# A hybrid decoder step on one core: output gathers issued first, gates by tanh, expert weights in 4 KB rows, unused slots left out

### What does this kernel compute?

```python
    merged = jax.nn.sigmoid(g_s) * y_ssd + jax.nn.sigmoid(g_a) * y_att
...
def routed_experts(xf, expert, gate, w_gate, w_up, w_down):
...
    yb = lax.map(expert_mlp, (xb, block_e)).reshape(-1, D_MODEL)   # (silu(x Wg) * (x Wu)) Wd, Wg/Wu 1024x512, Wd 512x1024
    contrib = yb[dest].astype(jnp.float32) * gate.reshape(-1)[order][:, None]
    return jax.ops.segment_sum(contrib, tok_sorted, num_segments=t).astype(xf.dtype)
...
    x = x + hier_moe(...)        # then the final RMSNorm of x is the output
```

### Which lines change?

Four parts, all in this diff.
- Output: 18 row buffers instead of 4, every gather is issued before the first root, and VectorE adds four tiles ahead.
- Gates: tanh(x/2) on ScalarE, then 0.5x+0.5 in one VectorE instruction.
- Expert weights: contraction rows are dealt to partitions so that a descriptor covers 4 KB (two rows of gate or up, one of down) instead of 8 KB; the token rows and the routing weights follow that order, and the product `own_h` is no longer strided.
- Slots: unused slots hold the index 65536, which the gather leaves out by its bounds check; the result rows are scattered by GpSimd, again without the unused ones, instead of stored whole. All indices come by one load. All 48 blocks of `moe_rows` are set to zero by one store on ScalarE's queue at the start of the projections. VectorE forms the whole remainder, and ScalarE copies the result rows.

```diff
@@ project
+            pool.memset(zero[:, :], 0.0).then_inc(zero_made, 1)     # first thing on GpSimd
-            for b in range(NMORE):
-                pool.dma_start(e.y_rows[(NBASE + b) * P:(NBASE + b + 1) * P, :], zero[:, :]).then_inc(zero_stored, 16)
-            pool.wait_ge(zero_stored, 16 * NMORE)
...
+            act.wait_ge(zero_made, 1)
+            act.dma_start(e.y_rows.rearrange("(b p) d -> p b d", p=P), bc(zero[:, :].unsqueeze(1), [P, NBASE + NMORE, D])).then_inc(zero_stored, 16)
@@ ssd_chunks
-                    act.activation(go[:, b], ps[:, 7, 0:NW], ACT.Exp, scale=-1.0).then_inc(s["gate_exp"], 1)
+                    act.activation(go[:, b], ps[:, 7, 0:NW], ACT.Tanh, scale=0.5).then_inc(s["gate_tanh"], 1)
...
-                    dve.tensor_scalar(go[:, part % 2], go[:, part % 2], 1.0, None, ALU.add)
-                    dve.drain()
-                    dve.reciprocal(go[:, part % 2], go[:, part % 2]).then_inc(s["gate_out"], 1)
+                    dve.tensor_scalar(go[:, part % 2], go[:, part % 2], 0.5, 0.5, ALU.mult, ALU.add).then_inc(s["gate_out"], 1)
@@ expert_piece
-        return w.rearrange("o (p k) c -> p (o k) c", k=KD)[:, 4 * part:4 * part + 4, :]
-    return w.rearrange("o (p k) c -> p (o k) c", k=KE)[:, 2 * part:2 * part + 2, :]
+        return w.rearrange("o (k p j) c -> p (o k) (j c)", p=P, j=2)[:, 2 * part:2 * part + 2, :]
+    return w.rearrange("o (k p) c -> p (o k) c", p=P)[:, 2 * part:2 * part + 2, :]
@@ expert_blocks
-                def load_index(n, b):
-                    sp.dma_start(idx[b][:, :], e.slot_tok[bass.ds(n * P, P), :]).then_inc(idx_ready[b], 16)
+                sp.dma_start(idx[:, :], e.slot_tok[0:count * P, :].rearrange("(n p) o -> p (n o)", p=P),
+                             allow_slow_non_contiguous=True).then_inc(idx_ready, 16)
...
-                    pool.indirect_dma_start(xg[b][:, :], None, e.xm_rows, bass.IndirectOffsetOnAxis(ap=idx[b][:, 0:1], axis=0)).then_inc(x_ready[b], 16)
-                def low(g, r, q):
-                    pool.wait_ge(s["w_high"], g + 1)
-                    take_low(pool, w[q][:, 0, DVE_SHARE:], raw[:, r, DVE_SHARE:], w[q][:, 1, DVE_SHARE:]).then_inc(s["low_pool"], 1)
+                    pool.tensor_copy(idx_now[b][:, :], idx[:, bass.ds(n, 1)])
+                    pool.drain()
+                    pool.indirect_dma_start(xg[b][:, :], None, e.xm_rows, bass.IndirectOffsetOnAxis(ap=idx_now[b][:, 0:1], axis=0),
+                                            bounds_check=TP - 1, oob_is_err=False).then_inc(x_ready[b], 16)
+                def scatter(n, b):
+                    pool.wait_ge(s["y_ready"], n + 2)
+                    pool.tensor_copy(dst_now[b][:, :], dst[:, bass.ds(n, 1)])
+                    pool.drain()
+                    pool.indirect_dma_start(e.y_rows, bass.IndirectOffsetOnAxis(ap=dst_now[b][:, 0:1], axis=0), y[:, b], None,
+                                            bounds_check=count * P - 1, oob_is_err=False).then_inc(stored[b], 16)
...
-                def out(n, b):
-                    act.wait_ge(s["y_ready"], n + 2)
-                    act.dma_start(e.y_rows[bass.ds(n * P, P), :], y[:, b]).then_inc(stored[b], 16)
+                def rows(n, b, m, done):
+                    act.wait_ge(s["used"], done)
+                    if not (isinstance(m, int) and m == 0):
+                        act.wait_ge(stored[b], m * 16)
+                    act.activation(y[:, b].rearrange("p (h c) -> p h c", h=2), ps[:, 5:7, :], ACT.Copy).then_inc(s["y_ready"], 1)
...
-                    take_low(dve, w[q][:, 0, 0:DVE_SHARE], raw[:, r, 0:DVE_SHARE], w[q][:, 1, 0:DVE_SHARE]).then_inc(s["low_dve"], 1)
+                    take_low(dve, w[q][:, 0, :], raw[:, r, :], w[q][:, 1, :]).then_inc(s["w_low"], 1)
...
-                    dve.tensor_tensor(h[:, :].rearrange("p (k c) -> p c k", k=KE), act_g[:, :].rearrange("p (c k) -> p c k", k=KE),
-                                      ps[:, 3, :].rearrange("p (c k) -> p c k", k=KE), ALU.mult).then_inc(s["h_ready"], 1)
+                    dve.tensor_tensor(h[:, :], act_g[:, :], ps[:, 3, :], ALU.mult).then_inc(s["h_ready"], 1)
@@ output
+            for t in range(TILES):
+                for i in range(2):
+                    pool.indirect_dma_start(y[i][t][0:rows(t), :], None, e.y_rows,
+                                            bass.IndirectOffsetOnAxis(ap=e.dest[0:rows(t), i, t:t + 1], axis=0)).then_inc(row_ready[i][t], 16)
+            for t in range(TILES):
+                pool.wait_ge(s["meaned"], t + 1)
+                pool.tensor_tensor(rs[0:rows(t), t:t + 1], ss[0:rows(t), t:t + 1], e.mhalf[0:rows(t), 0:1], ALU.pow).then_inc(s["rooted"], 1)
...
-            add(0)
+            AHEAD = 4
+            for t in range(AHEAD):
+                add(t)
             for t in range(TILES):
                 mean(t)
-                if t + 1 < TILES:
-                    add(t + 1)
+                if t + AHEAD < TILES:
+                    add(t + AHEAD)
                 scale(t)
```

More of the change, by code:

```diff
@@ L283, in scale @@
                 else:
-                    spread = xn[:, t % 2, :].rearrange("p (k c) -> p c k", k=KD)
-                    dve.tensor_scalar(spread, x[:, t, :].rearrange("p (c k) -> p c k", k=KD), rs[:, t:t + 1], None, ALU.mult)
+                    spread = xn[:, t % 2, :].rearrange("p (k j c) -> p k c j", k=KD // 2, j=2)
+                    dve.tensor_scalar(spread, x[:, t, :].rearrange("p (k c j) -> p k c j", k=KD // 2, j=2), rs[:, t:t + 1], None, ALU.mult)
                     dve.drain()
-                    last = dve.tensor_tensor(spread, spread, gtok.rearrange("p (c k) -> p c k", k=KD), ALU.mult)
+                    last = dve.tensor_tensor(spread, spread, gtok.rearrange("p (k c j) -> p k c j", k=KD // 2, j=2), ALU.mult)
                 last.then_inc(scaled, 1)
@@ L2340 @@
 NR = NGR + NE
+PAD = 1 << 16
 def routing(e, xT, wr, bias, loaded):
@@ L2386, in _ @@
         def _(pool):
-            pool.memset(zero[:, :], 0).then_inc(s["zero_made"], 1)
+            pool.memset(zero[:, :], PAD).then_inc(s["zero_made"], 1)
             pool.iota(wt[:, :], pattern=[[-1, EPG]], base=EPG, channel_multiplier=0, allow_small_or_imprecise_dtypes=True)
@@ L2550, in expert_piece @@
     if q < 4:
-        return w.rearrange("o (p k) c -> p (o k) c", k=KD)[:, 4 * part:4 * part + 4, :]
-    return w.rearrange("o (p k) c -> p (o k) c", k=KE)[:, 2 * part:2 * part + 2, :]
+        return w.rearrange("o (k p j) c -> p (o k) (j c)", p=P, j=2)[:, 2 * part:2 * part + 2, :]
+    return w.rearrange("o (k p) c -> p (o k) c", p=P)[:, 2 * part:2 * part + 2, :]
 def expert_blocks(e, name, count, raw, raw_ready):
     nc, ps = e.nc, e.ps
-    names = ("w_high", "low_dve", "low_pool", "used", "turned", "xt_high", "xt_low", "silu_ready", "h_ready", "ht_ready",
-             "ht_high", "ht_low", "y_ready", "gather_go")
+    names = ("w_high", "w_low", "used", "turned", "xt_high", "xt_low", "silu_ready", "h_ready", "ht_ready",
+             "ht_high", "ht_low", "y_ready")
     s = {n: e.sem(f"{name}_{n}") for n in names}
     two = lambda n: [e.sem(f"{name}_{n}{i}") for i in range(2)]
-    idx_ready, x_ready, stored = two("idx_ready"), two("x_ready"), two("stored")
+    idx_ready, x_ready, stored = e.sem(f"{name}_idx_ready"), two("x_ready"), two("stored")
     LAST = count - 1
-    DVE_SHARE = 3 * PIECE // 4
     with ExitStack() as st:
@@ L2570, in expert_blocks @@
         w = [sb(f"w{q}", [P, 2, PIECE]) for q in range(PIECES)]
-        idx = [sb(f"idx{i}", [P, 1], I32) for i in range(2)]
+        idx = sb("idx", [P, count], I32)
+        dst = sb("dst", [P, count], I32)
+        unused = sb("unused", [P, count], I32)
+        idx_now = [sb(f"idx_now{i}", [P, 1], I32) for i in range(2)]
+        dst_now = [sb(f"dst_now{i}", [P, 1], I32) for i in range(2)]
         xg = [sb(f"x{i}", [P, D]) for i in range(2)]
@@ L2591, in _ @@
             def _(sp):
-                def load_index(n, b):
-                    sp.dma_start(idx[b][:, :], e.slot_tok[bass.ds(n * P, P), :]).then_inc(idx_ready[b], 16)
                 def load(g, r, n, q):
[L2596 to L2601, removed]
+                    sp.wait_ge(s["w_low"], g + (1 - RAW))
+                    dst = raw[:, r, :].rearrange("p (k c) -> p k c", k=2)
                     sp.dma_start(dst, expert_piece(e, n, q)).then_inc(raw_ready[r], 16)
                 def cycle(i, par, m):
[L2605 to L2608, removed]
                     for q in range(PIECES):
                         load(i * PIECES + q, slot(par, q), i if q < 4 else i + (-1), q)
-                load_index(0, 0)
-                load_index(1, 1)
+                sp.dma_start(idx[:, :], e.slot_tok[0:count * P, :].rearrange("(n p) o -> p (n o)", p=P),
+                             allow_slow_non_contiguous=True).then_inc(idx_ready, 16)
                 for r in range(2):
@@ L2645, in _ @@
+                def cycle(i, par, m):
+                    pool.wait_ge(s["turned"], i + 1)
```

(70 more changed lines are left out.)

31 lines of the change are left out of this document (11 added, 20 removed).

### What does the profiler show before the change?

The page is one execution under the profiler, slowest core; times in us unless marked ns, Lnnn a source line. Parts: engine busy times, 40 slices in busy tenths (PEclk is TensorE's granted clock), DMA queues, the critical chain, the costliest instruction groups (busy, mean ns, idle before and its releaser), DMA issues. The chain is left out here.

```text
span 3096.6 us, 35991 instructions
## 1 busy us (share of the span) xinstructions
PE 2579.9 (83%) x12575; PEld 1983.3 (64%) x12575; DVE 1556.0 (50%) x1450; ACT 857.0 (28%) x1369; POOL 1097.5 (35%) x573
## 2 busy tenths in 40 slices
PE   2999997989968999876999959789636999999970
PEld 2999997878845555544666648554515777777760
DVE  3455410243747566652333243224345888888864
ACT  2111111101012222232122100311105666666641
POOL 4222221113344433331110121011026687777853
PEclk7999999978989999996999979899667999999995
DMA  4222434413652322226323163213126999999964
GB/s 141 68 81 88 131 96 163 138 50 107 191 163 93 113 80 80 89 66 215 100 67 88 58 199 86 95 41 109 43 82 230 342 359 356 366 365 351 370 242 171
DMA packets 297293, 485.87 MB, mean 157 GB/s; under 512 B 29820, under 2 KB 234228, under 8 KB 270492
## 3 DMA queue, kind: packets, MB, share of 16 engines
q1 hardware_dynamic: 224772, 382.57, 36.7%
q10 hardware_dynamic: 59696, 58.00, 5.5%
q0 software_dynamic: 12736, 44.12, 3.8%
HBM read 378.92 MB, written 108.13 MB: 157 GB/s over the span
## 5 line engine op out<-in xcount | busy, mean ns | idle before, releaser
L168 POOL TENSOR_TENSOR own_w<-expert_raw,own_w 128x512 fp32r<-128x512 f32 x192 | 465.0, 2435 | 162.1 <-ACT own_w L2745 160.2
L168 DVE TENSOR_TENSOR own_w<-expert_raw,own_w 128x1536 fp32r<-128x1536 f32 x192 | 432.6, 2271 | 115.9 <-ACT own_w L2745 114.8
L2745 ACT ACTIVATE own_w<-expert_raw 128x2048 fp32r<-128x2048 f32 x192 | 366.0, 1916 | 177.3 <-DMA expert_raw<-in_w_e_up 63.6
L174 PE MATMUL ps<-x_high,wring 128*128 128x344 f32 x816 | 264.2, 324 | 22.4 <-POOL wring L168 17.3
L176 PE MATMUL ps<-x_high,wring 128*128 128x344 f32 x816 | 261.7, 321 | 0.0
L175 PE MATMUL ps<-x_low,wring 128*128 128x344 f32 x816 | 260.5, 319 | 0.0
L1343 PE MATMUL ps<-y_all,w_down 128*128 128x344 f32 x768 | 252.1, 465 | 6.0 <-issue 5.5
L174 PE MATMUL ps<-own_w,own_xt 128*128 128x512 f32 x512 | 214.3, 418 | 40.6 <-DVE own_w L168 28.2
L964 PE MATMUL ps<-x_turned,gate_w 128*128 128x344 f32 x768 | 237.3, 463 | 8.9 <-ACTq L1044 8.9
L964 PEld LDWEIGHTS ps<-x_turned,gate_w 128*128 128x128 f32 x768 | 149.0, 195 | 104.7 <-issue 24.2
L175 PE MATMUL ps<-own_w,own_xt 128*128 128x512 f32 x512 | 207.4, 405 | 0.0
(11 more groups left out here) (441 smaller groups left out, 4957.9 us busy)
## 6 DMA issues: line engine op xcount, KB each, us to landing
expert_raw<-in_w_e_gate SPq DMA_DIRECT2D x64, 1024.0 KB, 8.1
expert_raw<-in_w_e_up SPq DMA_DIRECT2D x64, 1024.0 KB, 6.3
expert_raw<-in_w_e_down SPq DMA_DIRECT2D x64, 1024.0 KB, 7.8
w_raw<-in_w_in SPq DMA_DIRECT2D x34, 512.0 KB, 5.3
moe_rows<-own_y ACTq DMA_DIRECT2D x32, 512.0 KB, 8.0
xb_rows<-conv_rows POOLq DMA_DIRECT2D x20, 512.0 KB, 5.8
ssd_xb<-xb_rows SPq DMA_DIRECT2D x8, 1280.0 KB, 9.3
gate_cols<-gate_out SPq DMA_DIRECT2D x48, 172.0 KB
```

The lines of the kernel that those rows point to most:

```text
L168: return eng.tensor_tensor(low.bitcast(F32R), x, high, ALU.subtract)
L174: pe.matmul(out, r(lhs[1]), r(rhs[1]), start=start, stop=False)
L2745: act.activation(w[q][:, 1, :].bitcast(F32R), raw[:, r, :], ACT.Copy).then_inc(s["w_high"], 1)
```

### How fast was the old version?

| stretch, us | length | PE | DVE | ACT | POOL | granted clock | DMA share | GB/s |
|---|---|---|---|---|---|---|---|---|
| 100 to 200, projections | 100 | 98.09 | 52.63 | 17.12 | 26.23 | 1.00 | 0.25 | 75 |
| 1000 to 1100, SSD chunks | 100 | 91.26 | 59.77 | 25.28 | 42.83 | 0.98 | 0.33 | 111 |
| 2500 to 2700, experts | 200 | 185.72 | 170.87 | 131.66 | 156.71 | 0.99 | 0.96 | 359 |
| 2700 to 2900, experts | 200 | 186.03 | 169.16 | 133.46 | 154.53 | 0.98 | 0.96 | 364 |
| 3050 to 3097, output | 47 | 0.00 | 26.17 | 8.05 | 18.85 | 0.50 | 0.48 | 170 |

### Did it help?

The kernel now needs 2.8% less time.

The kernel after takes 2999.14 us (median of four runs, 2998.16 to 3012.46). Against the kernel before the ratio is 0.9717, with a 95% interval of 0.9673 to 0.9761. The profiled executions have spans of 3096.6 and 2996.3 us, 100.3 us apart.

The account below looks back on a forecast made before the run. The prediction took TensorE's 18.9 busy us to bound an expert block, with DMA needing 17 to 18.3 us. It summed 3084 - 38 (experts) - 25 (output) - 18 (gates) + 12 (zero rows) = 3015 us, 8 times in 10 within 2970 to 3060.

Parts of the forecast that it names:

- the experts: Expert stage: a block falls from 20.4 to 19.2 us, 32 times 1.2, 38 us gained.
- the output: Output stage: with all gathers issued first, about 43 us instead of 68, 25 us gained.
- the gates: SSD chunks: VectorE loses reciprocals and about half the additions; of some 45 idle TensorE us perhaps 18 are gained.
- the zero rows: Start of the projections: 25 MB stored instead of 8 beside weight loads make TensorE wait, 12 us lost.
- GpSimd's part slows VectorE's: Expert remainders: VectorE alone needs 1.25 ns an element, 15.4 us for six of 2048, and stays under 18.9 us.
- DMA traffic and TensorE as the limits of a block: Experts: DMA then needs 17 to 18.3 us a block, so TensorE's 18.9 busy us bound it.
- 4 KB rows: Expert weight queue: 370 to 405 GB/s, so weights need 17.0 to 15.5 us a block.
- the slower end: Table reloads twice per head group, remainders at 1.48 ns an element, ScalarE's queue blocked 70 us: about 3130 us; slower 0.07.
- its other part: Experts, within the slower end: VectorE's whole remainders stay at 1.48 ns an element, 18.2 us in six, over 20.7 a block.

### Why the time came out within the range, and where the sum was wrong

The forecast was 3015 us, from 38 us gained in the experts, 25 in the output, 18 in the gates and 12 lost to the zero rows, 69 us in all. 2999.14 us were measured (ratio 0.9717). In the profiles the experts gave 65.5 us, the output 15.0, the SSD chunks 15.8, and the zero rows cost next to nothing, 100.3 us in all. By medians it was 85 us (3084.37 to 2999.14); the profiled execution before was 14 us slower than its median. That the total stayed within the range is partly luck: the experts were taken 27 us too low and the zero rows 12 us too dear, the output set off 10 us of that, and a range of 45 us downwards held the rest.

**The main cause** is that VectorE forms the remainders of the weight pieces without GpSimd. This alone, put into the kernel before, shortened the expert stage from 665.7 to 630.9 us and the kernel to 0.9893 of its time (0.9813 to 0.9973). In the kernel before TensorE waited 21.5 us for GpSimd's quarters; in that run it did not wait for GpSimd at all. A quarter took GpSimd 1.30 us while VectorE copied out of PSUM, and 2.87 us when it started together with VectorE's part, so that it ended 1.2 us later than that part. VectorE without GpSimd's quarters takes 2.29 us for all 2048 columns, as long as it took for 1536 beside GpSimd (2.27 us). The Trainium skill, "SBUF — State Buffer", section "Who interferes with whom", says that a VectorE instruction with two SBUF inputs contends with a GpSimd instruction that reads SBUF; these durations agree. The forecast had it that GpSimd's part slows VectorE's, but used it only to see that VectorE would not become the limit, and put no gain on it.

Of the 34.8 us 20 were idle time of TensorE and 15 were busy time with the same number of matmuls (610 us before, 595 then). The granted clock of the stage was 0.97 before and 0.99 then; how much of the 15 us belongs to it stays open.

**The step that failed: DMA traffic and TensorE as the limits of a block.** The forecast took a DMA share of 0.96 at 359 GB/s and a TensorE busy 0.93 for limits, credited the left-out slots with more than 1 us a block, and let TensorE's 18.9 busy us bound the rest. DMA was not the limit, and a block could go below 18.9 us of TensorE. With every slot gathered and scattered again, 0.5 MB more a block, the new kernel moved 412 GB/s and was no slower (ratio 0.9651, 0.9586 to 0.9716, beside 0.9717), with TensorE busy 400 of 400 us. The kernel before with only its traffic cut (unused slots not gathered, half of each block's result rows not stored) came to 0.9954 (0.9918 to 0.999), its expert stage 9 us shorter where saved bytes would have given 45. And TensorE's busy time was not fixed: with the same 2680 matmuls it was 610 us of the stage before and 580 after, and the block shrank to 18.2 us, to 17.8 with all slots moved. There TensorE does bound the block. A share near one with a rate that other runs surpass is not saturation.

**4 KB rows.** The forecast expected the weight queue to rise from 370 towards 405 GB/s. It stayed at 370 of its own busy time, and reached 401 only when all slots were moved again. Yet the rows matter once GpSimd is free: put back to 8 KB in the new kernel, with what belongs to them, they made the expert stage 22.5 us longer (622.7 us; ratio 0.9772, 0.9706 to 0.9839). TensorE then waited 17.2 us for gathered token rows, because GpSimd stood 6.3 us ahead of each scatter instead of 2.2 and reached the next gather late. The strided product on VectorE that goes with 8 KB, put back alone, cost nothing (stage 600.9 us). In the old kernel the 4 KB rows alone gave nothing (ratio 0.9983, 0.9949 to 1.0018), since the late quarters still held it. Why GpSimd stands longer ahead of its transfers beside 8 KB packets was not measured by itself. The Trainium skill, "DMA: Bandwidth & Descriptors", section "SWDGE vs HWDGE vs iDMA", gives a packet as preferably at most 4096 bytes and as the point where a DMA engine changes between its queues; that GpSimd's transfers fared worse beside 8 KB packets agrees with it, but no run isolates the engine's choice.

The two effects make 34.8 + 22.5 = 57.3 of 65.5 us. The other 8 us lie between the old kernel with the whole remainder on VectorE (stage 630.9 us) and the new one with 8 KB rows (622.7 us) and stay open: the result copy on ScalarE, the scatter by GpSimd and the one index load were not tried alone, and 8 us are no more than such stretches differ by chance.

**Output: the mechanism right, a reading and the size missed.** The forecast was 43 us for the stage, the trace has 54.1 (before: 69.1). It put nearly all of VectorE's 44.9 us of waits down to gathers held back by earlier additions. But 21.8 us of them lie ahead of the first row, and only 22.8 us between rows; of these 1.7 us are left. The 27 VectorE instructions of 1.28 us are there. What the sum left out is above all GpSimd's order, 8.0 of the 11 us missed: all 18 gathers, 2942.2 to 2966.5 us, stand ahead of the first root, so VectorE waited 5.1 us for it, and once its additions ahead were used up it waited another 0.7 us for each of the last four roots. With output and gates put back the kernel took 0.9809 (0.9753 to 0.9864) of the time of before.

**Gates: right.** 18 us were forecast; 15.8 us lie between the profiles before and after, and 17.3 us came back with the gates put back. The stretch took 479.6 to 490.2 us in five traces with the old gates and 470.7 to 473.4 us in four with the new ones. VectorE lost far more work there, 98.8 us (157.4 to 58.6), but TensorE was busy 0.90 of the stretch before. No table load appeared between exp and tanh, and the slower end that was built on it did not come. Nor did its other part: a whole remainder took VectorE 2.29 us, 1.12 ns an element, instead of 1.48.

**Zero rows: the loss did not come.** 25 MB took 78.5 us to land beside the projections, while all queues together moved 411 GB/s, and a weight load took 16.5 us to land instead of 4.1. That is longer than a weight tile lasts, 12.7 us from one rounding to the next, but the loads run two tiles ahead. Only the second tile came late (its rounding at 78.71 instead of 72.45 us), and by the third, at 94.29 instead of 93.72 us, nearly all of it was made up: TensorE was busy 97.72 of the second 100 us instead of 98.09, and the last rounding of a weight tile started at 472.6 instead of 471.9 us.

### What carries over to other kernels?

Where two engines share one elementwise job and each half stretches beside the other, compare the sum with one engine doing all: here the helper's quarter saved VectorE nothing (2.27 us for three quarters, 2.29 us for the whole) and came late itself. Before crediting saved bytes, look for the wait that ends last on the limiting engine; the saving counts only if that wait is a transfer. A share near one does not prove a limit, and parts of a change may be worth nothing alone and much after another part.

### What did the runs show of the hardware?

- Rows left out by the bounds check of an indirect transfer save bytes but no packets: 144 a transfer with and without them, some 60 of them now under 512 B. The DMA share was 1.00 against 1.03 while the rate fell from 412 to 373 GB/s, and the weight queue beside them fell from 401 to 370 GB/s of its busy time. I had taken half the bytes for half the cost. Where the time goes was not isolated.
- A store of 25 MB from one zero tile took 78.5 us (all queues together 411 GB/s) without stopping ScalarE, whose queue issued it: the issue took 454 ns, and its first activation began 21 us later, with the store under way.
- The same quarter of a remainder (128x512, two inputs in SBUF) took GpSimd 1.30 us beside a VectorE copy out of PSUM and 2.87 us beside a VectorE instruction with two inputs in SBUF.
